# Pacing GpSimd's gathers in the last stage: value rows three at a time, coefficients by the batch, a ring of six rows

## The chip, the cores and the metric

The kernel runs on one core of a Trainium2 chip. The metric is device time in microseconds from launch to end; the numbers given are medians of repeated runs, and one further execution was recorded by the hardware profiler.

## What is computed

A hybrid decoder block on one sequence of 512 tokens, width 1024, one layer:

```python
h = modulate(rms_norm(x, norm1_g), sh1, sc1)
# gated convolution (512 channels) and forgetting attention (8 heads of 64)
x = x + g1 * (concat([y_conv, y_att]) @ w_out)
h2 = modulate(rms_norm(x, norm2_g), sh2, sc2)
x = x + g2 * peer_ffn(h2, ...)

# peer_ffn: 8 heads x 16 experts picked for each token out of 128 x 128 = 16384
u = eu[it]                       # it: (tokens, 128) picked experts
a = gelu(einsum('ckd,cd->ck', u, ht)) * gt
out = einsum('ck,ckd->cd', a, ev[it])
```

The expert part dominates. `expert_u` and `expert_v` hold 16384 rows of 1024 float32 each, 64 MB apiece.

## The kernel before, in words

The weights lie in one HBM tensor, `w_stream`, in chunks of 128 x 1024 float32 (512 KB). 128 chunks hold `expert_u` (from chunk `C_U`), 128 hold `expert_v` (from `C_E`).

The tokens are treated in two halves of 256. Projections use a split of every factor into a high and a low float32r part: ScalarE copies `raw` to `whi`, GpSimd or VectorE subtracts to `wlo`, and TensorE makes three products (lines 1349 to 1351).

**The u stage** (up to about 820 us) streams the 128 `expert_u` chunks for the second half of the tokens. Each chunk's scores for all 128 experts in it are put through gelu into `gout` and stored to the HBM scratch `gelu_spill`. GpSimd computes `wlo` here (line 548). VectorE ranks experts and scatters the gates of the first half into a dense table in HBM.

**The last stage** treats the two halves in different ways at the same time.

- *First half, dense.* For each of 128 steps e, TensorE computes the scores of `expert_u` chunk e again for these 256 tokens (`again`, 24 matmuls, lines 1349 to 1351), ScalarE takes gelu (line 851), VectorE multiplies by the dense gates into `prod` (line 1282, `make_prod`), and TensorE adds `prod` times the `expert_v` chunk to the output in PSUM (`v_tile`, line 1626, recorded as 16 matmuls). SyncE loads 512 KB of `raw` (line 397) and 512 KB of `values_in` (line 403) for each step, and every fourth step 512 KB of gates (line 481). ScalarE copies them (lines 831 and 837); VectorE makes `wlo` (line 1289, `again_lo`).
- *Second half, gathered.* For each of the 256 tokens only the 128 picked experts count. Tokens lie on the partitions in two tiles (t = 0, 1). For slot n = 0 to 127 and tile t, with m = 2n + t, GpSimd issues an indirect DMA that gathers 128 rows of `expert_v` (512 KB, one row for each token) into a ring of row tiles (line 578, `fetch_row`), and another that gathers the 128 gelu values, 4 bytes each, into one column of `coef` (line 584, `fetch_coef`). VectorE multiplies eight columns of coefficients at a time by their gates (line 1295, `scale_coefs`) and adds row tile times coefficient to `acc` (line 1309, `add_rows`).

GpSimd's order is written out by hand: two last `wlo` chunks, a wait for the addresses, `ROWS` = 10 rows, then `ahead` = 16 coefficients, then alternately row m and coefficient m + 6. A row waits only until the tile that it overwrites has been added (`row_added`); a coefficient waits for nothing. VectorE's order is also fixed: in each step e first `make_prod`, then `again_lo`, then the additions due by then, from step 5 on, at `rows_done(e)` slots of 128; a step adds one slot (two rows), and 5 of 123 steps add two (four rows). `dve.drain()` before each slot waits until VectorE's earlier writes are done.

SyncE, ScalarE and TensorE run the last stage in hardware loops (bodies of 8, 4 and 2 steps); GpSimd's and VectorE's code is unrolled. The DMAs of SyncE go through one queue (q1 in the profile), those of GpSimd through another (q0).

Of the kernel before, what the change touches and what calls it, by code (L numbers as in the profile page):

```python
# [22 lines left out]
F32 = mybir.dt.float32  # L23
# [3 lines left out]
ALU = mybir.AluOpType  # L27
# [3 lines left out]
P = 128  # L31
D = 1024
# [7 lines left out]
NK = 128  # L40
# [25 lines left out]

HALF = T // 2
PAIR = TT // 2
ROWS = 10
COEFS = 4  # L70
COEF_RING = 8
BEHIND = 5
# [16 lines left out]
def build(nc, x_t, small, w_fg, sub_keys, w_ada, w_front, out_t):  # L89
# [3 lines left out]
    with ExitStack() as ctx:  # L93
# [3 lines left out]
        def sem(name):  # L97
            return ctx.enter_context(nc.semaphore(name))
# [31 lines left out]
        def at(name, kib, shape, dt):  # L130
            n = 4 if dt != BF16 else 2
            for d in shape[1:]:
                n *= d
            assert area + kib * 1024 + n <= area + AREA, (name, area, kib, n)
            return nc.alloc_sbuf_tensor_at(name, shape, dt, offset=int(area + kib * 1024))
# [76 lines left out]
        prod = at("prod", 4, [P, RING, HALF], F32)  # L212

        value = at("value", 22, [P, PAIRED, D], F32)
        rows = [at(f"rows{m}", (14, 18, 30, 34, 38, 42, 46, 50, 54, 58)[m], [P, D], F32) for m in range(ROWS)]
        acc = at("acc", 86, [P, PAIR, D], F32)
        coef = at("coef", 94, [P, PAIR, P], F32)
        gate_of = at("gate_of", 95, [P, PAIR, P], F32)
# [102 lines left out]
        places_ready = sem("places_ready")  # L321
        row_in = [sem(f"row_in{s}") for s in range(ROWS)]
        coef_in = [sem(f"coef_in{b}") for b in range(COEF_RING)]
        u_lo_ready = sem("u_lo_ready")
        row_added = sem("row_added")
# [195 lines left out]
        def _(pool):  # L521
# [51 lines left out]
            def fetch_row(m):  # L573

                n, t, slot = m // PAIR, m % PAIR, m % ROWS
                if m >= ROWS:
                    pool.wait_ge(row_added, m - ROWS + 1)
                g.indirect_dma_start(rows[slot][:, :], None, w_front.rearrange("c p n -> (c p) n"),  # L578
                                     bass.IndirectOffsetOnAxis(row_at[:, t * P + n:t * P + n + 1], 0))\
                 .then_inc(row_in[slot], 16)  # L580

            def fetch_coef(m):
                n, t = m // PAIR, m % PAIR
                g.indirect_dma_start(coef[:, t, n:n + 1], None,  # L584
                                     gelu_dram.rearrange("e p (t o) -> (e p t) o", o=1),
                                     bass.IndirectOffsetOnAxis(coef_at[:, t * P + n:t * P + n + 1], 0))\
                 .then_inc(coef_in[n // COEFS % COEF_RING], 16)
# [3 lines left out]
            pool.wait_ge(places_ready, 1)  # L591
            for m in range(ROWS):
                fetch_row(m)
            for s in range(RING):
                pool.wait_ge(gelu_stored[s], 16 * (NK // RING + 1))
            ahead = 4 * COEFS
            for m in range(ahead):
                fetch_coef(m)
            for m in range(ROWS, PAIR * NK):
                fetch_row(m)  # L600
                k = m - ROWS + ahead
                if k < PAIR * NK:
                    fetch_coef(k)
# [271 lines left out]
        def _(dve):  # L875
            v = nc.vector
# [182 lines left out]
            for h in range(HEADS + 1):  # L1059
                b = h % 2  # L1060
                if h < HEADS:
# [3 lines left out]
                    for q in range(TT):  # L1065
                        n = (q + 1) * P
# [122 lines left out]
            def weights_normed(pair):  # L1189
                dve.wait_ge(gate_exp, pair + 1)  # L1190
                grouped = picked[:, 2, pair * HALF:(pair + 1) * HALF].rearrange("p (g a) -> p g a", a=TOPK)
                sums, roots = (esum[:, m, pair * PAIR * PH:(pair + 1) * PAIR * PH] for m in range(2))
                v.tensor_reduce(sums, grouped, AX.X, ALU.add)
                dve.drain()
                v.reciprocal(roots, sums)
                dve.drain()
                return v.tensor_tensor(grouped, grouped, roots.unsqueeze(2).to_broadcast([P, PAIR * PH, TOPK]), ALU.mult)
# [76 lines left out]
            def make_prod(e):  # L1274

                g, s = e // GROUP, e % GROUP
                dve.wait_ge(gelu_done, NK + 3 + e)
                if s == 0:
                    dve.wait_ge(gate_in[g % 2], 16 * (g // 2 + 1))
                if e >= PAIRED:  # L1280
                    dve.wait_ge(values_used, e - PAIRED + 1)
                v.tensor_tensor(prod[:, e % PAIRED, :].rearrange("p (b t) -> p b t", t=TOK_BLOCK),  # L1282
                                gout[:, e % RING, :].rearrange("p (b t) -> p b t", t=TOK_BLOCK),
                                gates[:, g % 2, :, s * TOK_BLOCK:(s + 1) * TOK_BLOCK], ALU.mult).then_inc(prod_ready, 1)

            def again_lo(e):

                dve.wait_ge(hi_ready, C_E + e + 1)
                v.tensor_tensor(wlo[:, e % PAIRED, :], raw[:, e % RING, :], whi[:, e % PAIRED, :].bitcast(F32),  # L1289
                                ALU.subtract).then_inc(u_lo_ready, 1)  # L1290

            def scale_coefs(b):
                dve.wait_ge(coef_in[b % COEF_RING], 16 * PAIR * COEFS * (b // COEF_RING + 1))
                some = slice(b * COEFS, (b + 1) * COEFS)
                v.tensor_tensor(coef[:, :, some], coef[:, :, some], gate_of[:, :, some], ALU.mult)
                dve.drain()

            def add_rows(n):

                if n % COEFS == 0:  # L1300
                    scale_coefs(n // COEFS)
                for t in range(PAIR):
                    m = n * PAIR + t
                    dve.wait_ge(row_in[m % ROWS], 16 * (m // ROWS + 1))
                    row, factor = rows[m % ROWS][:, :], coef[:, t, n:n + 1]
                    if n == 0:
                        v.tensor_scalar(acc[:, t, :], row, factor, None, ALU.mult).then_inc(row_added, 1)
                    else:
                        v.scalar_tensor_tensor(acc[:, t, :], row, factor, acc[:, t, :], ALU.mult, ALU.add)\  # L1309
                         .then_inc(row_added, 1)  # L1310

            def rows_done(e):

                return max(0, e - BEHIND) * NK // (NK - BEHIND)

            for e in range(NK):
                make_prod(e)
                if e + PAIRED < NK:
                    again_lo(e + PAIRED)
                if e == 3:  # L1320
                    weights_normed(1)
                    dve.drain()
                    v.tensor_copy(gate_of[:, :, :].rearrange("p t n -> p (t n)"), fetched[2])
                    dve.drain()
                for n in range(rows_done(e), rows_done(e + 1)):
                    dve.drain()
                    add_rows(n)

            for j in range(DK):
                dve.wait_ge(out_done, j // 2 + 1)  # L1330
# [371 lines left out]
```

## Time and profile before

| what | value |
|---|---|
| median of 3 runs | 1760.33 us (1759.59 to 1766.31) |
| profiled execution, its own time | 1761.04 us |
| its span, first to last instruction | 1759.2 us |
| TensorE busy, share of the span | 94% |
| VectorE, ScalarE, GpSimd busy | 67%, 39%, 58% |
| mean granted TensorE clock | 0.963 of full |
| bytes moved by DMA | 441.92 MB, mean 251 GB/s |
| of it by GpSimd's queue q0 | 134.38 MB, 21.0% of the 16 engines' time |

The span is the time in the rows; the profiled execution lasted 1.8 us longer than its span and 0.7 us longer than the median. A recorded matmul's end is modelled, so matmuls overlap in the rows: the distance of their starts tells their pace. "issue" as the reason of an idle time means that the profile shows nothing that the engine waited for; "remote" means that it was released by a semaphore event whose sender the profile does not name.

### The profile page before, as it was taken

The numbers are of one execution on the slowest core, as the hardware profiler recorded it, in microseconds if no ns is written. First come the engines' busy times: TensorE is split into PE (matmuls) and PEld (weight loads), VectorE is DVE, ScalarE is ACT, GpSimd is POOL, SyncE is SP. The second block draws the span as 40 slices with busy tenths as digits, with TensorE's granted clock in tenths as the row PEclk, the third lists the DMA queues.
The fourth block names the chain that finished last, engine by engine and source line by source line (L and its number), as shares of the span: only waits on it lengthen the run. The fifth ranks groups of instructions, "written<-read, shape, count | busy, mean of one in ns | idle before, by whom it ended". The sixth has DMA issues, their size and how long they took to land.

```text
span 1759.2 us, 29269 instructions
## 1 busy us (share of the span) xinstructions
PE 1654.5 (94%) x10186; PEld 1481.8 (84%) x10186; DVE 1172.4 (67%) x1885; ACT 694.6 (39%) x1001; POOL 1024.6 (58%) x714
## 2 busy tenths in 40 slices
PE   6999999999999999999699989999999999998998
PEld 4776667789999999999599878888788888987887
DVE  6585556788969898797265665557556556664566
ACT  3444332335755555544233323323333333332232
POOL 4332114336887777778376666666556666755651
PEclk8899999999999999999799999999999899998999
DMA  7324336224778888888499888888778888987983
GB/s 288 123 74 158 115 109 238 70 80 135 226 232 246 288 251 282 281 289 267 169 337 339 330 306 322 308 333 319 286 293 325 304 336 302 351 297 271 334 287 144
DMA packets 173941, 441.92 MB, mean 251 GB/s; under 512 B 22976, under 2 KB 72256, under 8 KB 173760
## 3 DMA queue, kind: packets, MB, share of 16 engines
q1 hardware_dynamic: 128832, 306.93, 50.8%
q0 software_dynamic: 45056, 134.38, 21.0%
q8 instruction: 22, 0.36, 0.1%
q14 instruction: 31, 0.25, 0.0%
HBM read 405.58 MB, written 35.65 MB: 251 GB/s over the span
## 4 chain that ended last, share of the span: by engine, by line
PE 51%; issue 29%; POOL 17%; DMA 1%; DVE 1%; POOLq 0%; ACT 0%; DVEq 0%; SPq 0%; ACTq 0%
PE ps L1626 26%; POOL wlo L548 16%; PE ps L1351 8%; PE ps L1350 8%; PE ps L1349 8%; PE ps L1418 1%; DMA gelu_spill<-gout 1%; DMA xt<-x_t 0%; POOL alo L567 0%; DVE xt L1334 0%; DVE acc L1309 0%; POOLq L547 0%; POOLq L569 0%; PE ps L1411 0%; PE ps L1410 0%
## 5 line engine op out<-in xcount | busy, mean ns | idle before, releaser
L1349 PE MATMUL ps<-ahi,whi 128*128 128x256 f32 (+1 forms) x2320 | 720.1, 310 | 12.0 <-issue 10.3
L1351 PE MATMUL ps<-ahi,wlo 128*128 128x256 f32 (+1 forms) x2320 | 697.2, 301 | 20.1 <-issue 20.0
L1350 PE MATMUL ps<-alo,whi 128*128 128x256 f32 (+1 forms) x2320 | 695.4, 300 | 21.1 <-issue 20.7
L548 POOL TENSOR_TENSOR wlo<-raw,whi 128x1024 fp32r<-128x1024 f32 x178 | 441.0, 2486 | 358.1 <-ACT whi L615 357.9
L1626 PE MATMUL ps<-prod,value 128*128 128x256 f32 x2048 | 481.1, 385 | 18.6 <-issue 17.9
L1351 PEld LDWEIGHTS ps<-ahi,wlo 128*128 128x128 f32 x2320 | 452.2, 195 | 40.3 <-issue 29.3
L1350 PEld LDWEIGHTS ps<-alo,whi 128*128 128x128 f32 x2320 | 452.6, 195 | 32.8 <-issue 19.6
L1349 PEld LDWEIGHTS ps<-ahi,whi 128*128 128x128 f32 x2320 | 452.4, 195 | 31.8 <-issue 18.4
L578 POOL DMA_INDIRECT rows<-w_stream,row_at x256 | 304.9, 1191 | 259.7 <-DVE acc L1309 161.0
L1626 PEld LDWEIGHTS ps<-prod,value 128*128 128x128 f32 x2048 | 385.3, 193 | 77.4 <-issue 30.6
L1309 DVE SCALAR_TENSOR_TENSOR acc<-rows,coef,acc 128x1024 f32<-128x1024 f32 x254 | 315.1, 1281 | 12.5 <-issue 1.7
L584 POOL DMA_INDIRECT coef<-gelu_spill,coef_at x256 | 266.8, 1042 | 78.0 <-issue 78.0
L1282 DVE TENSOR_TENSOR prod<-gout,gates 128x256 f32<-128x256 f32 x128 | 54.6, 427 | 332.4 <-ACT gout L851 235.2
L837 ACT ACTIVATE value<-values_in 128x1024 f32<-128x1024 f32 x128 | 135.4, 1058 | 269.0 <-PE ps L1626 141.9
L615 ACT ACTIVATE whi<-raw 128x1024 fp32r<-128x1024 f32 x176 | 185.2, 1054 | 38.8 <-DMA raw<-w_stream 27.0
L1289 DVE TENSOR_TENSOR wlo<-raw,whi 128x1024 fp32r<-128x1024 f32 x126 | 154.4, 1226 | 52.1 <-ACT whi L831 32.5
L851 ACT ACTIVATE gout<-ps 128x256 f32<-128x256 f32 x128 | 49.0, 383 | 353.3 <-remote 210.0
L831 ACT ACTIVATE whi<-raw 128x1024 fp32r<-128x1024 f32 x128 | 134.2, 1049 | 0.0
L788 ACT ACTIVATE gout<-ps 128x256 f32<-128x256 f32 x125 | 47.9, 383 | 158.7 <-PE ps L1351 158.4
L930 DVE SCALAR_TENSOR_TENSOR adasum<-ada,silu,adasum 128x1024 f32<-128x1024 f32 x41 | 61.7, 1504 | 15.9 <-DMA ada<-w_ada 12.9
L1238 DVE TENSOR_TENSOR gblock<-gblock,ps 128x512 f32<-128x512 f32 x64 | 41.1, 684 | 23.4 <-ACT gblock L812 23.3
L1232 DVE TENSOR_TENSOR onehot<-same_key,ps 128x1024 fp32r<-128x1024 bf16 x32 | 39.1, 1222 | 2.4
(218 smaller groups left out, 1238.4 us busy)
## 6 DMA issues: line engine op xcount, KB each, us to landing
raw<-w_stream SPq DMA_DIRECT2D x304, 512.0 KB
values_in<-w_stream SPq DMA_DIRECT2D x128, 512.0 KB
ada<-w_ada SPq DMA_DIRECT2D x48, 512.0 KB, 5.1
gelu_spill<-gout SPq DMA_DIRECT2D x128, 128.0 KB, 4.1
gate_spill<-gblock SPq DMA_DIRECT2D x8, 2048.0 KB, 8.9
gates<-gate_spill SPq DMA_DIRECT2D x32, 512.0 KB
rows<-w_stream,row_at POOLq DMA_INDIRECT x256
coef<-gelu_spill,coef_at POOLq DMA_INDIRECT x256
```

The costliest lines, as they stand in the source:

```text
L548: g.tensor_tensor(wlo[:, s, :], raw[:, s, :], whi[:, s, :].bitcast(F32), ALU.subtract)\
L578: g.indirect_dma_start(rows[slot][:, :], None, w_front.rearrange("c p n -> (c p) n"), bass.IndirectOffsetOnAxis(row_at[:, t * P + n:t * P ...
L584: g.indirect_dma_start(coef[:, t, n:n + 1], None, gelu_dram.rearrange("e p (t o) -> (e p t) o", o=1), bass.IndirectOffsetOnAxis(coef_at[:, ...
L615: a.activation(whi[:, slot, :], raw[:, slot, :], ACT.Copy).then_inc(hi_ready, 1)
L831: a.activation(whi[:, s % PAIRED, :], raw[:, s, :], ACT.Copy).then_inc(hi_ready, 1)
L837: a.activation(value[:, s % PAIRED, :], values_in[:, s, :], ACT.Copy).then_inc(values_ready, 1)
L1289: v.tensor_tensor(wlo[:, e % PAIRED, :], raw[:, e % RING, :], whi[:, e % PAIRED, :].bitcast(F32), ALU.subtract).then_inc(u_lo_ready, 1)
L1309: v.scalar_tensor_tensor(acc[:, t, :], row, factor, acc[:, t, :], ALU.mult, ALU.add)\
L1349: mm(out, shi, mhi, start=n == 0, stop=False)
L1350: mm(out, shi, mlo, start=False, stop=False)
L1351: last = mm(out, slo, mhi, start=False, stop=n == len(pairs) - 1)
L1626: last = mm(ps[:, j // 2, j % 2 * HALF:(j % 2 + 1) * HALF], value[:, slot, column(j)], prod[:, slot, :], start=False, stop=final, skip_gro ...
```

## The change

Five things change.

1. The ring of row tiles has 6 places, not 10.
2. Before row m is asked for, GpSimd also waits until row m - 3 has landed in full (`row_in` at 16 times the uses of its place).
3. Before the first coefficient of a batch of eight is asked for, GpSimd waits until all eight of the batch before have landed.
4. `ahead` is written `2 * PAIR * COEFS`, which is 16 as before (`4 * COEFS`).
5. VectorE adds single rows: `rows_done` counts rows of 256, and each row has its own `drain`. From step 5 on a step adds two rows, and 10 of 123 steps add three.

```diff
-ROWS = 10
+ROWS = 6
+IN_FLIGHT = 3
...
             def fetch_row(m):
                 n, t, slot = m // PAIR, m % PAIR, m % ROWS
                 if m >= ROWS:
                     pool.wait_ge(row_added, m - ROWS + 1)
+                if m >= IN_FLIGHT:
+                    landed = m - IN_FLIGHT
+                    pool.wait_ge(row_in[landed % ROWS], 16 * (landed // ROWS + 1))
...
             def fetch_coef(m):
                 n, t = m // PAIR, m % PAIR
+                b = n // COEFS - 1
+                if m % (PAIR * COEFS) == 0 and b >= 0:
+                    pool.wait_ge(coef_in[b % COEF_RING], 16 * PAIR * COEFS * (b // COEF_RING + 1))
...
-            ahead = 4 * COEFS
+            ahead = 2 * PAIR * COEFS
...
-            def add_rows(n):
-                if n % COEFS == 0:
+            def add_row(m):
+                n, t = m // PAIR, m % PAIR
+                if m % (PAIR * COEFS) == 0:
                     scale_coefs(n // COEFS)
-                for t in range(PAIR):
-                    m = n * PAIR + t
-                    dve.wait_ge(row_in[m % ROWS], 16 * (m // ROWS + 1))
...
             def rows_done(e):
-                return max(0, e - BEHIND) * NK // (NK - BEHIND)
+                return max(0, e - BEHIND) * PAIR * NK // (NK - BEHIND)
...
-                for n in range(rows_done(e), rows_done(e + 1)):
+                for m in range(rows_done(e), rows_done(e + 1)):
                     dve.drain()
-                    add_rows(n)
+                    add_row(m)
```

## Rows read from the trace of the kernel before

**Rows 1.** The page's chain that ended last, shares of the span.
```profile
PE 51%; issue 29%; POOL 17%; DMA 1%; DVE 1%; POOLq 0%; ACT 0%; DVEq 0%; SPq 0%; ACTq 0%
```

**Rows 2.** The chain in order of time: start us, us, what; three of its steps.
```profile
867.10 3.46 PE ps L1626 x16
873.43 3.46 PE ps L1626 x16
879.76 3.46 PE ps L1626 x16
```

**Rows 3.** Busy time by stretch: us, PE, PEld, DVE, ACT, POOL (x count), clock, DMA share, GB/s.
```profile
865.00:960.00 95.00, 95.00 (x603) 88.83 (x602) 58.00 (x62) 35.99 (x46) 59.44 (x51) 1.00 0.88 317
960.00:1745.00 785.00, 732.03 (x4345) 664.24 (x4343) 457.25 (x470) 254.85 (x325) 486.43 (x436) 0.96 0.83 306
...
434.00:780.00 346.00, 346.00 (x2886) 346.00 (x2885) 302.55 (x442) 196.77 (x296) 268.58 (x110) 1.00 0.83 260
```

**Rows 4.** Waits between 900 and 1740 us: who waited for whom, total us, times, longest.
```profile
DVE prod L1282 <- ACT gout L851: 210.3, 51, 12.5
ACT gout L851 <- remote: 191.5, 33, 12.5
POOL rows L578 <- DVE acc L1309: 159.3, 34, 7.0
...
DVE acc L1309 <- issue: 1.7, 4, 0.4
```

**Rows 5.** TensorE's timeline around 1013 us: start, us, instruction, idle before.
```profile
1013.28 0.38 PE L1626 MATMUL ps<-prod,value 128*128 128x256 f32 x1 [0.62 <-issue]
1014.02 0.38 PE L1349 MATMUL ps<-ahi,whi 128*128 128x256 f32 x1 [0.36 <-issue]
1014.75 0.28 PE L1350 MATMUL ps<-alo,whi 128*128 128x256 f32 x1 [0.35 <-issue]
```

**Rows 6.** GpSimd's timeline in the episode near 1134 us.
```profile
1133.05 0.95 POOL L578 DMA_INDIRECT rows<-w_stream,row_at  x1 [0.31 <-issue]
1134.30 0.94 POOL L584 DMA_INDIRECT coef<-gelu_spill,coef_at  x1 [0.30 <-issue]
1141.68 1.74 POOL L578 DMA_INDIRECT rows<-w_stream,row_at  x1 [6.44 <-DVE acc L1309]
```

**Rows 7.** The same episode by single microseconds, columns as in rows 3.
```profile
1135.00:1136.00 1.00, 0.09 (x1) 0.11 (x2) 0.00 (x0) 0.00 (x0) 0.24 (x1) 1.00 0.68 221
...
1137.00:1138.00 1.00, 0.68 (x6) 0.68 (x6) 0.14 (x1) 0.55 (x2) 0.00 (x0) 1.00 0.19 74
1138.00:1139.00 1.00, 1.00 (x8) 1.00 (x7) 0.48 (x2) 1.00 (x2) 0.00 (x0) 0.67 0.00 0
```

**Rows 8.** The start of the gathers in stretches of 10 us, columns as in rows 3.
```profile
824.00:834.00 10.00, 10.00 (x59) 9.17 (x58) 1.65 (x2) 5.37 (x6) 7.70 (x8) 1.00 0.98 363
834.00:844.00 10.00, 3.68 (x11) 2.22 (x10) 0.00 (x0) 0.00 (x0) 7.55 (x8) 0.70 0.88 355
844.00:854.00 10.00, 2.05 (x5) 1.44 (x5) 1.72 (x2) 1.33 (x2) 7.74 (x8) 0.50 0.03 2
854.00:864.00 10.00, 6.80 (x25) 5.69 (x24) 2.96 (x6) 2.38 (x3) 0.57 (x1) 0.61 0.37 122
```

**Rows 9.** GpSimd's timeline there: third and tenth row, first and sixteenth coefficient.
```profile
823.85 0.94 POOL L578 DMA_INDIRECT rows<-w_stream,row_at  x1 [0.31 <-issue]
...
832.90 0.94 POOL L578 DMA_INDIRECT rows<-w_stream,row_at  x1 [0.30 <-issue]
834.14 0.95 POOL L584 DMA_INDIRECT coef<-gelu_spill,coef_at  x1 [0.30 <-issue]
...
852.87 1.70 POOL L584 DMA_INDIRECT coef<-gelu_spill,coef_at  x1 [0.30 <-issue]
```

**Rows 10.** The page's groups of the gathers and the additions: busy, mean ns, idle before.
```profile
L578 POOL DMA_INDIRECT rows<-w_stream,row_at x256 | 304.9, 1191 | 259.7 <-DVE acc L1309 161.0
...
L1309 DVE SCALAR_TENSOR_TENSOR acc<-rows,coef,acc 128x1024 f32<-128x1024 f32 x254 | 315.1, 1281 | 12.5 <-issue 1.7
L584 POOL DMA_INDIRECT coef<-gelu_spill,coef_at x256 | 266.8, 1042 | 78.0 <-issue 78.0
```

**Rows 11.** VectorE's timeline: a `wlo`, the pair of additions behind it.
```profile
1017.72 1.23 DVE L1289 TENSOR_TENSOR wlo<-raw,whi 128x1024 fp32r<-128x1024 f32 x1 [0.52 <-ACT whi L831]
1019.04 2.48 DVE L1309 SCALAR_TENSOR_TENSOR acc<-rows,coef,acc 128x1024 f32<-128x1024 f32 x2
```

**Rows 12.** GpSimd's timeline beside it: a gather that overlaps an addition.
```profile
1020.59 1.74 POOL L578 DMA_INDIRECT rows<-w_stream,row_at  x1 [6.34 <-DVE acc L1309]
```

More of the change, by code:

```diff
@@ L214, in build @@
         value = at("value", 22, [P, PAIRED, D], F32)
-        rows = [at(f"rows{m}", (14, 18, 30, 34, 38, 42, 46, 50, 54, 58)[m], [P, D], F32) for m in range(ROWS)]
+        rows = [at(f"rows{m}", 38 + 4 * m, [P, D], F32) for m in range(ROWS)]
         acc = at("acc", 86, [P, PAIR, D], F32)
@@ L1296, in scale_coefs @@
                 dve.drain()
-            def add_rows(n):
-                if n % COEFS == 0:
+            def add_row(m):
+                n, t = m // PAIR, m % PAIR
+                if m % (PAIR * COEFS) == 0:
                     scale_coefs(n // COEFS)
-                for t in range(PAIR):
-                    m = n * PAIR + t
-                    dve.wait_ge(row_in[m % ROWS], 16 * (m // ROWS + 1))
[L1305 to L1310, printed above, removed]
+                dve.wait_ge(row_in[m % ROWS], 16 * (m // ROWS + 1))
+                row, factor = rows[m % ROWS][:, :], coef[:, t, n:n + 1]
+                if n == 0:
+                    v.tensor_scalar(acc[:, t, :], row, factor, None, ALU.mult).then_inc(row_added, 1)
+                else:
+                    v.scalar_tensor_tensor(acc[:, t, :], row, factor, acc[:, t, :], ALU.mult, ALU.add)\
+                     .then_inc(row_added, 1)
             def rows_done(e):
-                return max(0, e - BEHIND) * NK // (NK - BEHIND)
+                return max(0, e - BEHIND) * PAIR * NK // (NK - BEHIND)
             for e in range(NK):
```

## The prediction

> **What bounds the kernel now.** I read the page's chain first: half of it is TensorE, but 29% is "issue", time in which nothing visible was waited for [rows 1]. The chain in order of time shows what a step of the last stage costs when nothing disturbs it: the v_tile pieces begin 6.33 us apart [rows 2]. A step has 24 + 16 = 40 recorded matmuls. So the stretch table can be turned into steps: from 865 to 960 us 603 matmuls are 15.1 steps, which at 6.33 us is 95.4 us against 95 measured, no loss. From 960 to 1745 us 4345 matmuls are 108.6 steps, 687.6 us of work in 785 us: 97 us are lost (some records can be missing, so this is an upper estimate) [rows 3].
>
> What is the loss? Not late rows: VectorE waited 1.7 us in all before its additions. The waits run the other way, GpSimd for VectorE, VectorE for ScalarE's gelu, and that one for something unnamed, in pieces of up to 12.5 us [rows 4]. TensorE's own timeline in such a piece shows single matmuls 0.7 us apart, idle "issue" between them, where 0.12 us is their undisturbed distance (24 of them take 2.87 us, 6.33 less 3.46) [rows 2, 5]. TensorE gets its instructions late. I call this an episode.
>
> When does an episode end? Near 1134 us GpSimd issues its last gathers at 1133.05 and 1134.30, then finds the ring full and waits 6.4 us for VectorE, which itself stands behind TensorE [rows 6]. In the microsecond from 1137 the DMA share falls to 0.19 and TensorE is back at 6 matmuls, with 8 in the next, when the DMA engines are empty [rows 7]. It recovers when the gathers have drained.
>
> Are bytes the cause? The start of the gathers says no. GpSimd issues ten rows without a wait and then sixteen coefficients, up to 852.87 [rows 9]. From 844 to 854 us the DMA engines are 3% busy, yet TensorE issues 5 matmuls in 10 us, while GpSimd issues coefficient after coefficient [rows 8]. Before the gathers, at the same DMA share of 0.83, TensorE was busy 346 of 346 us [rows 3]. So the trigger is GpSimd's gather traffic, and its end is a pause of GpSimd. The clock adds to it: it was granted at 0.5 (1.2 GHz) after TensorE had fallen idle and stayed there past its return [rows 8].
>
> The Trainium skill ("Runtime: NRT & Kernel Launch", section "Instruction fetch mechanics") says that each engine fetches blocks of 256 instructions through its own DMA queue and that crossing a block is mostly hidden. By that rule the episodes would cost nearly nothing and pacing gathers would give nothing; here single matmuls stand 0.7 us apart [rows 5], so the measurement decides against "hidden".
>
> **Part 1: the row wait.** When does row m - 3 land? In the episode above the row issued at 1133.05 is in by 1138.0, when the DMA share is zero: at most 4.95 us [rows 6, 7]. Three rows earlier means, at GpSimd's fastest, three pairs of row and coefficient, 3 x (0.95 + 0.94 + 0.61) = 7.5 us [rows 6]. So in the steady stage the wait is satisfied before it is reached. Bounds: 0 where the row takes 4.95 us, and a wait of 3.6 us if under load it took 11.1 us, as the burst at the start allows (the tenth row was issued at 832.90, and its traffic is gone by 844) [rows 8, 9]. I take 0, since steady traffic is nearest to the row of 1133.
>
> **Part 2: the coefficient wait.** Once for eight rows, 30 times in the loop. The last coefficient of a batch was issued 2.5 us before the next one's turn, since a row stands between. The one issued at 1134.30 was in by 1138.0, at most 3.7 us [rows 6, 7]; landing behind a row gives 4.95. Wait: 1.2 to 2.45 us, or 0 if it lands sooner. On GpSimd the next row and seven coefficients are queued behind it, and VectorE waits for those rows. GpSimd's budget for eight rows, four steps, is 25.3 us. It spends 8 x (1.191 + 1.042) + 16 x 0.30 = 22.7 us [rows 6, 10], and with the wait 23.9 to 25.1. It fits, just. From 960 to 1745 it was idle 785 - 486 - 436 x 0.30 = 168 us [rows 3]; 30 waits take 37 to 74 of that. I cost it at nothing. The cover is the ring: six rows are three steps, 19 us ahead, less 5 us to land.
>
> **Part 3: the start.** This is where the change bites. Now 834 to 864 us hold 41 matmuls, one step, 6.5 us of work in 30: 23.5 us lost [rows 8]. After: three rows by 823.85 as now, the other three as fast as their third predecessors land, 5 us each at most, so the sixth at 828.9; coefficients start near 830.2, 1.25 us apart. The eighth goes at 838.9 and is in by 842.6. There GpSimd now stops until it has landed; nothing is in flight, and by rows 6 and 7 TensorE then recovers. The second eight run on to about 853, as before, but GpSimd's long waits for VectorE, the mark of an episode, come 34 times in 840 us, once in 25 us [rows 4], and the second eight take 10 us. So TensorE suffers from 834 to about 843, 9 of the 23.5 us: **14 us gained**. Bounds: 23.5 if no episode starts at all, 0 if the second eight start a new one at once.
>
> **Part 4: episodes later.** They begin while GpSimd issues without pause and end when the ring blocks it. A forced pause once in 25 us could end an episode early; but GpSimd, held back, then has more free places to fill during the next. The same number of gathers at the same latency is in flight on average. I take 0; bounds from half the 97 us gained to 30 lost.
>
> **Part 5: VectorE.** Two added rows start 1.20 us apart as a pair (2.48 less 1.28), and 1.28 + 0.09 with a drain between (the 0.09 from the end of the `wlo` at 1018.95 to 19.04) [rows 10, 11]: 0.17 x 128 = 22 us more. VectorE is busy 457 of 785 us [rows 3], and its rows are not on the chain: 0. Without that cover it would be 22. Three rows in the heaviest step, not four, saves 1.2 us five times, hidden as well. The ring's size alone changes nothing steady: a full ring admits as many rows as VectorE frees.
>
> Overlaps with additions stretch a gather: 1.74 us beside one, 0.95 without [rows 6, 11, 12]. With single rows GpSimd meets the same additions. The Trainium skill ("SBUF — State Buffer", the section on who interferes with whom) says that a VectorE operation with two SBUF inputs locks GpSimd out of the shared port; by it the stretched gathers stay as they are, and were all rows stretched, the batch would be 8 x (1.74 + 1.04) + 4.8 = 27.0 us, which is the slow rival below.
>
> **Sum.** 1759.2 - 14 + 0 = 1745.2 us span, plus the 1.8 us around it: 1747.0. The profiled execution stands 0.7 above the median, so 1746.
>
> **Rivals.** *No change, 1760:* the row wait never binds, and the second eight coefficients start a new episode. For it: one coefficient after another sufficed to keep TensorE down. Against: each pause in the trace brought it back.
>
> *Episodes shortened, 1700:* the pauses cut half of the 97 us: 1746 - 48 = 1698. For it: every episode ends with a pause of GpSimd, and the stretch to 960 us, at the same traffic, lost nothing. Against: the mean number in flight stays. Its limit, all 97 and 9 more at the start, is 1640.
>
> *GpSimd sets the pace, 1785:* if the batch wait exceeds 25.3 - 22.7 = 2.6 us, the rows come late, and VectorE, which takes instructions in order, delays `prod` and so v_tile. With a wait of a whole landing, 4.95 us, it is 27.7 us for four steps, 2.4 x 31 = 74 us; half of that, since TensorE's own episodes leave time to catch up, less 14: +23, so 1783 to 1785. For it: a margin of 2.6 us at most, stretched gathers. Against: GpSimd has 168 us idle.
>
> **How the numbers follow.** Forecast (1738 to 1751) 0.36, no change 0.18, episodes shortened 0.24, GpSimd's pace 0.22. A measurement can tell 0.5%, about 9 us. Under 1751.5: 0.30 from the forecast, 0.24 from the third case, 0.54 in all. Within: 0.06 and 0.16, 0.22. Slower: 0.22, and 0.02 from the bad edge of no change. The range reaches from the shortened episodes' middle, 1695, to 1790; what lies outside is deeper gain or a full 74 us.
>
> **What would show it.** A new wait of `coef` L584 for a landing, 30 of about 1 to 2.5 us; almost none on `rows` for one; matmuls between 844 and 854 near 60, not 5. From 960 on, a loss near 97 us with its episodes. I am wrong if VectorE's additions show idle time for DMA (pace), or if TensorE's "issue" idle falls widely in the steady stage.

## The result, and the profile after

The change made the kernel faster by 1.6%: 1729.2 us median against 1759.2, ratio 0.984 (0.980 to 0.988). Two more comparisons of the same two kernels gave 0.997 (0.993 to 1.002) and 0.986 (0.980 to 0.992). The times of either kernel spread over 20 to 40 us from one execution to the next, so a ratio is known to about half a per cent only. The ratios here leave out every execution more than 1.5% above the fastest of its kernel; with all of them the medians give 0.983, 0.992 and 0.991 for the three comparisons, and below 1.001 for e2, 0.982 for e3, 1.001 for e9 and 0.993 for e18. I had forecast 14 us, 0.8%; the first comparison showed 30.

The first profile of the changed kernel belongs to an execution of 1750 us, longer than the ten timed ones, so I read a second one, of 1723.2 us (span 1721.4). Lines of the page's parts 1, 4 and 5:

```profile
PE 1637.4 (95%) x10186; PEld 1470.4 (85%) x10186; DVE 1181.1 (69%) x1885; ACT 694.6 (40%) x1001; POOL 1027.0 (60%) x714
...
PE 51%; issue 29%; POOL 17%; DMA 1%; DVE 1%; POOLq 0%; SPq 0%; ACT 0%; DVEq 0%; ACTq 0%
...
L591 POOL DMA_INDIRECT coef<-gelu_spill,coef_at x256 | 283.7, 1108 | 166.8 <-DMA coef<-gelu_spill,coef_at 97.0
L1315 DVE SCALAR_TENSOR_TENSOR acc<-rows,coef,acc 128x1024 f32<-128x1024 f32 x254 | 326.3, 1285 | 82.7 <-DMA rows<-w_stream,row_at 56.5
L582 POOL DMA_INDIRECT rows<-w_stream,row_at x256 | 291.1, 1137 | 145.0 <-issue 78.3
```

The chain's shares are those of [rows 1]. Against [rows 10] two waits are new. GpSimd stands 97 us before coefficients for a landing, and VectorE stands 56.5 us before additions for rows; before the change it stood there 12.5 us in all, for whatever reason. The waits between 900 and 1640 us say it by number:

```profile
POOL coef L591 <- DMA coef<-gelu_spill,coef_at: 86.8, 24, 5.2
...
DVE acc L1315 <- DMA rows<-w_stream,row_at: 43.6, 29, 3.9
POOL rows L582 <- DVE acc L1315: 37.9, 10, 6.4
...
POOL rows L582 <- DMA rows<-w_stream,row_at: 5.3, 9, 1.9
```

A coefficient wait lasts 86.8 / 24 = 3.6 us. The row wait binds 9 times for 5.3 us in all. The stretches at the start of the gathers, in the columns of [rows 8]:

```profile
824.00:834.00 10.00, 10.00 (x62) 9.25 (x61) 3.26 (x4) 6.86 (x8) 4.94 (x5) 1.00 0.97 366
834.00:844.00 10.00, 10.00 (x66) 9.39 (x65) 2.95 (x6) 2.80 (x4) 7.17 (x8) 1.00 0.95 368
844.00:854.00 10.00, 10.00 (x66) 9.36 (x65) 5.22 (x7) 4.27 (x6) 6.06 (x6) 1.00 0.49 158
854.00:864.00 10.00, 7.27 (x40) 6.27 (x39) 0.22 (x1) 1.03 (x3) 5.65 (x6) 0.93 0.52 167
```

Where [rows 8] has 59, 11, 5 and 25 matmuls there are 62, 66, 66 and 40. The episode is not cut short: it does not begin until the last of these rows. GpSimd's timeline there:

```profile
825.15 1.75 POOL L582 DMA_INDIRECT rows<-w_stream,row_at  x1 [1.05 <-DMA rows<-w_stream,row_at]
828.67 0.93 POOL L582 DMA_INDIRECT rows<-w_stream,row_at  x1 [1.77 <-DMA rows<-w_stream,row_at]
831.55 0.93 POOL L582 DMA_INDIRECT rows<-w_stream,row_at  x1 [1.94 <-DMA rows<-w_stream,row_at]
...
846.19 0.94 POOL L591 DMA_INDIRECT coef<-gelu_spill,coef_at  x1 [2.88 <-DMA coef<-gelu_spill,coef_at]
```

Four pauses of 1 to 3 us break the start. One number more of the later stage: TensorE's own idle time for "issue" before a matmul, between 900 and 1640 us, is 44.6 us before and 44.2 us in this profile. The later episodes cost as much as they did.

**A measure for all runs.** An undisturbed step is 40 matmuls in 6.33 us. So a stretch's matmul count tells the time lost in it: 76 - n x 6.33 / 40 for 824 to 900 us ("start"), 740 - n x 6.33 / 40 for 900 to 1640 ("later"). The first gather is issued between 817.7 and 825.8 us, so the start is good to a microsecond or two (e12 is an exception, told there). The kernel before lost 23.9 and 87.4 us:

```profile
824.00:900.00 76.00, 58.53 (x329) 52.28 (x328) 24.04 (x30) 23.23 (x29) 40.35 (x38) 0.84 0.65 240
900.00:1640.00 740.00, 693.84 (x4124) 630.50 (x4123) 435.80 (x446) 242.44 (x308) 478.13 (x429) 0.96 0.86 316
```

| run | change against the kernel before | ratio (95%) | start n, us lost | later n, us lost |
|---|---|---|---|---|
| before | | | 329, 23.9 | 4124, 87.4 |
| first comparison | changed kernel | 0.984 (0.980 to 0.988) | 455, 4.0 | 4082, 94.0 |
| e1 | changed kernel | 0.997 (0.993 to 1.002) | 449, 4.9 | 4165, 80.9 |
| e2 | row wait for the first ten | 1.007 (1.000 to 1.013) | 371, 17.3 | 4231, 70.4 |
| e3 | row wait | 0.988 (0.978 to 0.997) | 367, 17.9 | 4434, 38.3 |
| e4 | coefficient wait | 1.023 (1.015 to 1.032) | 397, 13.2 | 4003, 106.5 |
| e5 | row wait, one coefficient pause | 0.986 (0.979 to 0.992) | 383, 15.4 | 4268, 64.6 |
| e6 | changed, no coefficient wait | 0.984 (0.979 to 0.989) | 419, 9.7 | 4172, 79.8 |
| e7 | both waits | 1.011 (1.007 to 1.016) | 369, 17.6 | 3970, 111.7 |
| e8 | ring of six | 0.996 (0.991 to 1.001) | 364, 18.4 | 4089, 92.9 |
| e9 | single rows in place of pairs | 1.004 (1.001 to 1.008) | 333, 23.3 | 4138, 85.2 |
| e10 | changed, ring of ten | 0.999 (0.995 to 1.004) | 420, 9.5 | 4188, 77.2 |
| e11 | 16 of 256 coefficients | 0.952 (0.946 to 0.958) | 359, 19.2 | 4681, -0.8 |
| e12 | narrow rows | 1.005 (0.999 to 1.010) | 277, 32.2 | 4205, 74.6 |
| e13 | changed kernel | 0.986 (0.980 to 0.992) | 445, 5.6 | 4062, 97.2 |
| e14 | changed, no row wait | 1.004 (0.999 to 1.009) | 396, 13.3 | 4081, 94.2 |
| e15 | as e6 | 0.986 (0.981 to 0.991) | 413, 10.6 | 4276, 63.3 |
| e16 | as e6, two in flight | 1.029 (1.025 to 1.034) | 436, 7.0 | 3910, 121.2 |
| e17 | the parts that help | 0.979 (0.974 to 0.983) | 450, 4.8 | 4274, 63.6 |
| e18 | as e6, four in flight | 0.988 (0.983 to 0.993) | 438, 6.7 | 4235, 69.8 |

The later column comes from one execution each and spreads by some 16 us for one kernel (94.0, 80.9, 97.2; 79.8, 63.3). I lean on the ratios for that stage, and on the column only where it differs by more. Runs of one group were timed on one chip beside each other (e1 to e4, e5 to e8, e9 to e12, e13 to e16, e17 and e18), and inside a group medians can be compared as well.

### The profile page after: what moved, and what is told of

It reads as the page before. It is cut to its first block, busy times and chain, and to the rows that moved or that the text cites. A ratio compares the mean times of both kernels' runs of the same rounds, so it can differ in the third digit from the quotient of the medians.

```text
span 1748.3 us, 29647 instructions
## 1 busy us (share of the span) xinstructions
PE 1650.3 (94%) x10186; PEld 1477.2 (84%) x10186; DVE 1183.0 (68%) x1885; ACT 695.1 (40%) x1001; POOL 1024.0 (59%) x714
## 4 chain that ended last, share of the span: by engine, by line
PE 91%; issue 4%; DVE 3%; DMA 1%; DVEq 0%; ACT 0%; SPq 0%; ACTq 0%
PE ps L1632 26%; PE ps L1355 18%; PE ps L1357 18%; PE ps L1356 18%; PE ps L1599 2%; DVE adasum L937 1%; PE ps L1484 1%; PE ps L1502 1%; PE ps L1566 1%; PE ps L1424 1%; DMA ada<-w_ada 1%; PE ps L1493 0%; DMA xt<-x_t 0%; DVE sqsum L902 0%; PE ps L1396 0%
## 5 line engine op out<-in xcount | busy, mean ns | idle before, releaser
L1356 PE MATMUL ps<-alo,whi 128*128 128x256 f32 (+1 forms) x2320 | 692.0, 298 | 13.2 <-issue 12.9
L1355 PEld LDWEIGHTS ps<-ahi,whi 128*128 128x128 f32 x2320 | 447.8, 193 | 33.0 <-issue 19.4
L582 POOL DMA_INDIRECT rows<-w_stream,row_at x256 | 285.8, 1116 | 174.5 <-DVE acc L1315 83.4
L591 POOL DMA_INDIRECT coef<-gelu_spill,coef_at x256 | 286.5, 1119 | 161.7 <-DMA coef<-gelu_spill,coef_at 91.5
L1315 DVE SCALAR_TENSOR_TENSOR acc<-rows,coef,acc 128x1024 f32<-128x1024 f32 x254 | 326.3, 1285 | 46.2 <-DMA rows<-w_stream,row_at 22.1
L1296 DVE TENSOR_TENSOR wlo<-raw,whi 128x1024 fp32r<-128x1024 f32 x126 | 154.6, 1227 | 50.0 <-ACT whi L838 32.2
L1245 DVE TENSOR_TENSOR gblock<-gblock,ps 128x512 f32<-128x512 f32 x64 | 41.1, 684 | 23.4 <-ACT gblock L819 23.3
```

The source lines that it names most:

```text
L591: g.indirect_dma_start(coef[:, t, n:n + 1], None, gelu_dram.rearrange("e p (t o) -> (e p t) o", o=1), bass.IndirectOffsetOnAxis(coef_at[:, ...
L1355: mm(out, shi, mhi, start=n == 0, stop=False)
L1356: mm(out, shi, mlo, start=False, stop=False)
```

## The experiments

### e1, the changed kernel again

> The changed kernel once more, for a second profile and a second measure of the ratio. Theory S (start): the gain is the episode at the start of the gathers, 23.8 us of late matmuls in the profile of before and none between 825 and 860 us in that of after; the later stage keeps its loss. Then this profile shows again no starved stretch before 860 us, a first step of the last stage at 6.3 us, and a later loss of 80 to 100 us; the ratio is 0.985 to 0.989. Theory P (pauses): the coefficient wait shortens the later episodes; then the later loss is under 75 us and the ratio near 0.98.

The first starved stretch comes after 854 us and is short, later loss 80.9 us: theory S by the profile. The ratio, 0.997, is closer to 1 than either theory said.

### e2, the row wait at the start alone

```diff
+IN_FLIGHT = 3
 (in fetch_row, ring of ten)
+                if m >= IN_FLIGHT and m < ROWS:
+                    landed = m - IN_FLIGHT
+                    pool.wait_ge(row_in[landed % ROWS], 16 * (landed // ROWS + 1))
```

> The kernel before with one thing added: among the first ten rows each waits until the third before it has landed; the later rows and all coefficients wait for nothing new. Theory S: no starved stretch at the start, 20 us gained, ratio 0.987 to 0.990. Theory P: at most 14 us at the start, since the sixteen coefficients still come without a pause; ratio 0.992 to 1. A rival, C (coefficients): the starved stretch stays, because coefficients one after another are what starves TensorE; ratio 1.

Ratio 1.007: theory S missed, and rival C, that the coefficients starve TensorE, came nearest. The stretches show why.

```profile
844.00:854.00 10.00, 10.00 (x66) 9.28 (x65) 1.84 (x3) 2.39 (x3) 7.56 (x9) 1.00 0.66 262
854.00:864.00 10.00, 4.41 (x10) 2.37 (x9) 2.18 (x4) 0.00 (x0) 7.56 (x9) 0.61 0.32 105
```

The rows no longer start an episode, but the sixteen coefficients behind them do, from 854 us on, and GpSimd issues them without a pause. Rows are not the only trigger.

### e3, the row wait for all rows

```diff
+                if m >= IN_FLIGHT:
+                    landed = m - IN_FLIGHT
+                    pool.wait_ge(row_in[landed % ROWS], 16 * (landed // ROWS + 1))
```

> The kernel before with the row wait for all 256 rows and a ring of ten, no coefficient wait. Theory S: the wait is satisfied before it is reached once the stage runs, so the same as with the start alone, ratio 0.987 to 0.990, GpSimd waiting for a row's landing under 5 us in all after 900 us. Theory P: as the run with the start alone; no more.

The start is as in e2 (367 matmuls against 371), yet the ratio is 0.988, and the two intervals don't meet. The medians are 1700.8 and 1733.5 us, 33 us apart, and the later column is 32 us apart. So the row wait helps later too, where I had costed it at nothing. Between 900 and 1640 us it binds 16 times, for 9.1 us:

```profile
POOL rows L582 <- DMA rows<-w_stream,row_at: 9.1, 16, 1.9
POOL coef L588 <- DMA rows<-w_stream,row_at: 3.0, 10, 0.3
```

(I read the second row, 0.3 us each, as the same wait seen from the instruction behind it; this is not shown.)

### e4, the coefficient wait alone

```diff
+                b = n // COEFS - 1
+                if m % (PAIR * COEFS) == 0 and b >= 0:
+                    pool.wait_ge(coef_in[b % COEF_RING], 16 * PAIR * COEFS * (b // COEF_RING + 1))
```

> The kernel before with the coefficient wait alone, ten rows at once at the start. My prediction's account: TensorE starves from 834 us and recovers in the pause between the two eights of coefficients, near 843 us: 14 us gained, ratio 0.992. Theory S: the ten rows start the episode; the pause may or may not end it, 0 to 14 us; the later stage as before: 0.992 to 1. Theory P: 14 us at the start and 10 to 30 later, ratio 0.975 to 0.986.

The start goes as my prediction's account had it: an episode from 835 us, then a pause of 3.76 us before the ninth coefficient, and TensorE back within it. Some ten us are gained there (13.2 lost, not 23.9). But the ratio is 1.023: the later stage loses more than that. GpSimd's timeline at the pause:

```profile
848.23 0.94 POOL L587 DMA_INDIRECT coef<-gelu_spill,coef_at  x1 [3.76 <-DMA coef<-gelu_spill,coef_at]
```

### e5, row wait and one coefficient pause

As e3, and in `fetch_coef`:

```diff
+                b = n // COEFS - 1
+                if m == PAIR * COEFS:
+                    pool.wait_ge(coef_in[b % COEF_RING], 16 * PAIR * COEFS * (b // COEF_RING + 1))
```

> The kernel before (ring of ten, pairs added) with the row wait for all rows and the coefficient wait once only, between the first and the second eight at the start. Theory A, formed on the first four runs: the start needs both waits (rows at once start the episode, sixteen coefficients at once do too), 19 us; later the row wait helps and the coefficient wait harms. Then no starved stretch before 870 us, a later loss as with the row wait alone (30 to 50 us), ratio 0.970 to 0.982. Rival R (run to run): the good result of the row wait alone was chance; then 0.985 to 0.995.

Theory A missed: 0.986 lies in rival R's range. Both pauses are there at the start, and still 15.4 us are lost. The episode only comes later, from 872 us on:

```profile
874.00:884.00 10.00, 2.02 (x7) 1.82 (x8) 1.05 (x2) 1.33 (x2) 6.75 (x8) 0.63 0.72 211
884.00:894.00 10.00, 8.09 (x37) 7.03 (x36) 7.34 (x8) 3.45 (x4) 5.77 (x5) 0.69 0.75 246
```

GpSimd's timeline tells e5 (first two lines) from the changed kernel (last three, from e1):

```profile
857.46 0.94 POOL L591 DMA_INDIRECT coef<-gelu_spill,coef_at  x1 [3.54 <-DMA coef<-gelu_spill,coef_at]
...
881.94 0.95 POOL L591 DMA_INDIRECT coef<-gelu_spill,coef_at  x1 [0.30 <-issue]
...
846.19 0.94 POOL L591 DMA_INDIRECT coef<-gelu_spill,coef_at  x1 [2.88 <-DMA coef<-gelu_spill,coef_at]
...
860.32 0.94 POOL L591 DMA_INDIRECT coef<-gelu_spill,coef_at  x1 [0.30 <-issue]
867.61 1.93 POOL L582 DMA_INDIRECT rows<-w_stream,row_at  x1 [6.35 <-DVE acc L1315]
```

With ten places GpSimd issues 20 gathers in a row behind the pause; with six the full ring stops it after 12. So the start takes three things: the row wait, the coefficient pause and the ring of six. All runs with the three lose 4.0 to 5.6 us there (both profiles of the changed kernel, e13, e17); with both waits and a ring of ten it is 15.4, 17.6 and 9.5 (e5, e7, e10).

### e6, the changed kernel without its coefficient wait

```diff
-                if m % (PAIR * COEFS) == 0 and b >= 0:
-                    pool.wait_ge(coef_in[b % COEF_RING], 16 * PAIR * COEFS * (b // COEF_RING + 1))
```

> The changed kernel without its coefficient wait: ring of six, row wait, single rows. Theory A: the start's episode comes back with the sixteen coefficients (15 to 19 us), but GpSimd no longer stands 90 us in coefficient waits and VectorE's waits for rows fall from 52 us to under 15: the later loss goes from 70 to 90 us down to 30 to 50; ratio 0.983 to 0.993, at or below the changed kernel's. Rival B (ring): the ring of six is what makes rows late; VectorE's waits stay above 30 us and the ratio is 1 to 1.01.

0.984, as good as the changed kernel. The start loses 5 us more. The later loss that theory A gave, 30 to 50 us, did not come (79.8).

### e7, both waits, ring of ten, pairs

```diff
 e3's edit and e4's edit together
```

> The kernel before with both waits, a ring of ten and pairs added: the changed kernel but for ring and single rows. Theory A: no starved stretch at the start, coefficient waits of 3 to 4 us each as in the changed kernel; VectorE's waits for rows nearly vanish since ten rows cover them, but the later loss stays at 70 to 95 us because TensorE's episodes, not rows, make it: ratio 0.985 to 1. Rival B (ring): the ring of six costs the 50 us of waiting; with ten the ratio is 0.965 to 0.98.

1.011, worse than both said. The nearest run is e5, which differs in the thirty later coefficient waits alone and was timed on the same chip: 1730.5 us against 1765.7. So with a ring of ten these waits cost 35 us, 2%.

### e8, the ring of six alone

```diff
-ROWS = 10
+ROWS = 6
```

> The kernel before with a ring of six rows and nothing else. Theory A: six rows at once are fewer than ten, but the sixteen coefficients follow sooner: the start's episode comes anyway, within 5 us of the same length; later the ring is full in either case; ratio 0.995 to 1.005. Rival B (ring): rows come late, VectorE waits over 20 us, ratio over 1.01.

0.996, as theory A had it; no row in its profile shows VectorE waiting for rows. At the start 18.4 us are lost, 5.5 less than with ten.

### e9, single rows alone

```diff
-                for n in range(rows_done(e), rows_done(e + 1)):
+                for m in range(rows_done(e), rows_done(e + 1)):
                     dve.drain()
-                    add_rows(n)
+                    add_row(m)
```

> The kernel before with VectorE's part of the change alone: single rows, each with its drain; ring of ten, no new waits. My prediction's account: hidden, ratio 1 (0.995 to 1.005). Rival V (VectorE): with at most three rows in a step the places of the ring come free more evenly, GpSimd's runs are shorter, and some of the changed kernel's gain is from here: 0.985 to 0.994.

1.004 (1.001 to 1.008): no gain from here. A small loss is not sure: the medians are 1750.3 and 1749.1 us.

### e10, the changed kernel with a ring of ten

```diff
-ROWS = 6
+ROWS = 10
```

> The changed kernel with a ring of ten for six; both waits and single rows stay. Theory F (free places): a held-back GpSimd leaves places free, and TensorE's starved stretch lasts until it has filled them; ten places give longer ones, as both waits with pairs did (1.011). And ten rows at the start put the coefficients 10 us later, and their starved stretch comes back. Ratio 1.003 to 1.015. Rival V (VectorE): single rows made the difference between 1.011 and the changed kernel; then 0.985 to 0.997.

0.999, between the two forecasts. Part of it is the start: with ten rows first, 9.5 us are lost there, not 4 to 5.6.

### e11, without the coefficient gathers

```diff
                 k = m - ROWS + ahead
-                if k < PAIR * NK:
-                    fetch_coef(k)
```

> The kernel before with only the first sixteen of 256 coefficient gathers; the other columns of coefficients are zero, so that part of the sum is left out, all else runs. They move 0.03% of the bytes. If bytes in flight make the episodes, they stay: later loss 60 to 97 us, ratio 0.97 to 1. If it is GpSimd's uninterrupted run of gathers, of whatever size, the loss nearly vanishes: GpSimd is busy half as long, 0.94 to 0.96; the start's stretch stays in both cases.

(The run also sets the other coefficient columns to zero and lets VectorE multiply them without a wait, so its output is not the kernel's.) One stretch of 740 us:

```profile
900.00:1640.00 740.00, 740.00 (x4681) 691.09 (x4680) 496.59 (x505) 278.78 (x350) 315.98 (x237) 1.00 0.94 349
```

TensorE is busy 740 of 740 us at full clock, though the DMA engines move more per microsecond than in any other run (349 GB/s). What is gone is 240 tiny gathers, and with them every long run: no more than four gathers follow each other without a pause. GpSimd is busy 316 us there, not 478.

### e12, rows an eighth as wide

```diff
-                g.indirect_dma_start(rows[slot][:, :], None, w_front.rearrange("c p n -> (c p) n"),
+                g.indirect_dma_start(rows[slot][:, 0:P], None, w_front.rearrange("c p n -> (c p) n"),
```

> The kernel before with value rows gathered 128 columns wide, not 1024; the other columns are left out of the sum (they are zero), the number of gathers is the same and their bytes an eighth. If bytes make the episodes, the later loss falls under 20 us and the start's stretch shrinks: 0.92 to 0.945. If it is the run of gathers of whatever size, the loss stays over 50 us and the ratio is 0.97 to 1.

The counterpart: the DMA share falls to 0.53, and nothing is gained, 1.005. One thing disturbs the comparison. To make the columns that are not gathered zero, VectorE clears the ring before it hands out the addresses, and the gathers begin at 831.0 us, not 821.2. TensorE stands meanwhile (first line below: 11 matmuls where [rows 8] has 59), before any gather and at a DMA share of 0.08. By these 48 matmuls the run carries some 8 us, 0.4%, of its own, and its start column is not comparable. Its later loss, 74.6 us, is within the spread of the kernel before.

```profile
824.00:834.00 10.00, 3.30 (x11) 2.56 (x10) 8.72 (x13) 1.33 (x2) 2.73 (x2) 0.74 0.08 21
...
900.00:1640.00 740.00, 697.31 (x4205) 635.16 (x4203) 440.86 (x453) 246.80 (x314) 488.44 (x436) 0.97 0.53 187
...
1250.00:1252.00 2.00, 1.03 (x4) 0.30 (x2) 0.00 (x0) 0.00 (x0) 1.39 (x3) 1.00 0.03 4
...
1258.00:1260.00 2.00, 2.00 (x10) 2.00 (x11) 1.06 (x2) 1.99 (x3) 0.00 (x0) 0.50 0.00 0
```

In the third row an episode runs with the DMA engines 3% busy while GpSimd issues; in the last GpSimd has stopped, and TensorE is back, at half its clock.

### e13 to e15, the two waits within the changed kernel, on one chip

e13 is the changed kernel. e14 takes its row wait out, e15 its coefficient wait (the edit of e6).

```diff
 e14:
-                if m >= IN_FLIGHT:
-                    landed = m - IN_FLIGHT
-                    pool.wait_ge(row_in[landed % ROWS], 16 * (landed // ROWS + 1))
```

> The changed kernel a third time, as the measure for the three beside it. Its first two ratios were 0.984 and 0.997; between them, 0.985 to 0.995, is what I expect here.

> The changed kernel without its row wait: ring of six, coefficient wait, single rows. Theory D (duty): TensorE starves when GpSimd issues without rest; the row wait spreads its gathers though it waits for little, above all at the start, where its removal brings the starved stretch back, cut to some 10 us by the pause between the eights. Then the later loss rises above that of the changed kernel and the ratio is 1.005 to 1.02. Rival N (nothing): the wait binds for 6 us in 780 and only the start changes: 6 to 10 us, 0.99 to 1.

> The changed kernel without its coefficient wait once more, now beside the changed kernel. Theory D: the pauses it takes from GpSimd make the runs between them longer, so they are worth nothing later, and they spare the start 6 us: within 0.5% of the changed kernel, 0.983 to 0.993. Rival: the coefficient wait harms by 2% as it did with a ring of ten; then this one is 0.97 to 0.98 where the changed kernel is 0.99.

0.986, 1.004 and 0.986; the medians are 1734.7, 1757.5 and 1727.5 us, and 1750.7 for the kernel before. Without the row wait the whole gain is gone, 23 us by the medians and 31 by the ratios, of which the start shows 13.3 - 5.6 = 8. The later columns of e13 and e14 (97.2 and 94.2) don't show the rest; but the profiled execution of e13 took 1753.3 us, 19 more than its median, so its column stands too high. The coefficient wait is worth nothing within what can be told.

### e16, two rows in flight

Against e6:

```diff
-IN_FLIGHT = 3
+IN_FLIGHT = 2
```

> The changed kernel without its coefficient wait and with two rows in flight for three. A row lands in 5 to 6 us, two in flight give a row every 2.8 us where 3.2 is the need. Theory D: GpSimd now waits for a landing before most rows, the gathers come evenly and TensorE starves less: later loss under 40 us, ratio 0.965 to 0.98. Rival L (late rows): GpSimd has no reserve, VectorE waits over 50 us for rows and TensorE with it: 0.99 to 1.02.

1.029, rival L, and beyond it.

```profile
DVE acc L1313 <- DMA rows<-w_stream,row_at: 309.5, 151, 5.2
POOL rows L582 <- DMA rows<-w_stream,row_at: 156.0, 72, 4.1
```

GpSimd waits 72 times for a landing, VectorE 151 times for a row. What does TensorE wait for between 900 and 1640 us? First the four lines of its matmuls in the kernel before, then the two in e16; there are no others:

```profile
PE ps L1351 <- issue: 14.7, 22, 1.5
PE ps L1626 <- issue: 12.6, 26, 1.0
PE ps L1350 <- issue: 12.1, 21, 1.2
PE ps L1349 <- issue: 5.2, 12, 1.1
...
PE ps L1630 <- DVE prod L1287: 78.2, 34, 6.4
PE ps L1630 <- issue: 0.5, 1, 0.5
```

The later episodes are gone: 0.5 us for "issue", not 44.6. What is lost instead, 121.2 us, is TensorE standing for `prod` behind VectorE's late additions. So theory D was right in its mechanism and rival L in the price.

This run separates two readings that e11 left together. Count the gathers that follow each other with less than 0.6 us between them. I call that an unbroken run. In the 740 us the kernel before issues 427 gathers, 371 of them in unbroken runs of ten or more. e16 issues 402, nearly as many and half of them tiny, in runs of at most 8, and e11 issues 236 in runs of at most 4. Neither has a later episode. Both keep one long run at the start, of 18 gathers in e16 and 26 in e11, and there an episode comes (7.0 and 19.2 us lost). So an episode needs a long run, and neither the number of gathers nor the tiny ones by themselves suffice. One doubt stays: in e16 TensorE stands 78 us for `prod`, and a late instruction could hide behind such a wait.

### e17, the parts that help

```diff
-ROWS = 10
+ROWS = 6
+IN_FLIGHT = 3
 (in words:)
+ the row wait of e3, the one coefficient pause of e5; pairs stay
```

> Ring of six, the row wait, pairs added, and the coefficient wait once only, between the first and second eight. From the parts: the start as in the changed kernel (first eight steps 5 us over their 6.33, not 24), the later stage as with the row wait and no coefficient wait (0.986 with its start stretch of 10 us; 6 us less of that), and 0.4% less for pairs instead of single rows: ratio 0.976 to 0.983. Rival: the parts do not add, the run-to-run spread of the later episodes hides them: 0.983 to 0.99.

0.979 (0.974 to 0.983), as forecast from the parts: 1700.9 us against 1734.5 on that chip. The changed kernel had 0.984, 0.997 and 0.986 in its three comparisons, so this is probably faster than the changed kernel too, but the two were not timed on the same chip.

### e18, four rows in flight

Against e6:

```diff
-IN_FLIGHT = 3
+IN_FLIGHT = 4
```

> The changed kernel without its coefficient wait and with four rows in flight for three, so that the row wait acts at the start and practically never later. Theory D: the few waits that bind catch GpSimd exactly when its gathers pile up, and without them the later loss is that of the kernel before: 0.994 to 1.003. Rival N: only the start counts; then it is within 0.4% of the run with three in flight, 0.983 to 0.990.

0.988, in rival N's range. Between 900 and 1640 us the wait binds only five times, and yet no loss against three in flight can be told. But the medians, 1722.6 against 1734.5 us, are at 0.993, between N and D, so the case is not closed.

```profile
POOL rows L582 <- DMA rows<-w_stream,row_at: 1.5, 5, 0.3
```

## Why the prediction was wrong in size

**The cause of the loss: right, and now tested.** The prediction took TensorE's late instructions for the loss and GpSimd's gathers for the trigger, not their bytes, and a pause of GpSimd for the end. e11 and e12 show the first from both sides: no loss at a DMA share of 0.94 once 240 tiny gathers are gone, most of the loss (74.6 us of 87.4) at 0.53 with all gathers there. e16 shows the second: with nearly all gathers there but no run longer than 8, TensorE's "issue" idle is 0.5 us.

**Part 3, the start: right place, wrong size, wrong detail.** I took 14 us, with the episode beginning at 834 us and ending in the pause between the two eights. With the coefficient wait alone it went so (e4, 11 us). In the changed kernel the row wait's pauses at 825 to 831 us and the coefficient pause at 846 us kept the long episode from beginning, and the ring of six stopped GpSimd after 860 us. 23.9 less 4.0 to 5.6 is 18 to 20 us, within my bound of 23.5. No part does it alone: 17.9 us are lost with the row wait (e3), 13.2 with the coefficient wait (e4), 18.4 with the ring (e8), and 15.4 with the two waits but ten places (e5). The prediction gave the ring no part in it.

**Part 1, the row wait: the step that failed.** "I take 0" was right by the waits, 5.3 us in 740, and wrong by the time: without it the changed kernel gains nothing (e14). I counted how long a wait lasts, and not the run of gathers that it breaks; and at the start I left its effect to the other wait. Five pairs of runs differ by this wait, and it gains 1.2 to 1.9% in each: before and e3, e2 and e3, e4 and e7, e8 and e6 (which also add single rows), e14 and e13. Between e2 and e3, whose starts are alike, it is 33 us of the later stage; 376 gathers stand in runs of ten or more in the one, 234 in the other.

**Part 2, the coefficient wait: mis-sized and costed wrongly.** It lasts 3.6 us where it binds, not 1.2 to 2.45; with the 2.5 us that I had between the last issue and the wait, a landing takes some 6.1 us and not 4.95 (an estimate). Why, no run shows. Costed at nothing, it cost 2.3% alone (e4) and 2.0% beside the row wait (e7 against e5), both with a ring of ten. Within the changed kernel, with a ring of six, it was worth nothing (e13 against e15).

**Part 4, later episodes: 0 was about right for the sum, and the reason was not.** The later loss is 94.0, 80.9 and 97.2 us against 87.4. I took 0 because as many gathers are in flight on average; by e16 their number is not what decides. That the row wait's help and the coefficient wait's harm cancel fits e3, e4 and e14, but was not measured as such. My other reason, that a held-back GpSimd finds more free places, fits e5 and the start, and e4 and e7; it was not tested by itself in the later stage.

**Part 5, VectorE: right.** e9 gives 1.004, and the ring by itself (e8) 0.996.

**The pace rival** was half right. VectorE did wait for rows, 43.6 us in 740, the sign by which I had said I would be wrong; but no cost of it is seen. In the profile of e13 it waited 1.7 us, and the later loss was larger, 97.2 us against 80.9. With two rows in flight the rival came fully true (e16).

The mean of the three ratios, 0.989, is 19 us, which is what the start shows. That the other 10 us of the first comparison's 30 are spread between executions is likely and not shown.

**Open.** How a long run of gathers keeps TensorE idle: the trace says "issue" and no more, and that the instructions arrive late is a reading of it. Why a few bound waits are worth 1.9% with a ring of ten (e3) while going from three to four in flight changes little with a ring of six (e15, e18). The loss does not follow the number of gathers in long runs: in e18 412 of 433 stand in runs of ten or more, and 69.8 us are lost, not 87.4. With one profile of each I can't tell the length of episodes from chance. No kernel here has both short runs of gathers and rows that come in time.

## What to carry to other kernels

When an engine shows "issue" idle, count its instructions in short stretches and look for what another engine does in the same stretch; here GpSimd's long unbroken runs of gathers counted, and their bytes did not. Break the burst at the start of a gather phase into groups with a landing between, and leave it few free places to run into. Be wary of a periodic wait in a queue that has little time to spare: GpSimd and its 0.30 us gaps fill some 80% of the 740 us, and the wait cost 2% with a ring of ten. A wait's worth can't be read from how long it binds: some 5 us of waiting decided 1.8%, so take it out and time it. And when a run is slower, ask anew what the engine waited for: in e16 the old loss had gone and another had taken its place.

## What was not expected of the hardware

- Taking out 240 gathers of 128 values of 4 bytes, 0.12 MB of 442, made the kernel 84 us faster (4.8% of 1749 us, e11).
- With runs of gathers no longer than 8, TensorE's idle time for "issue" fell from 44.6 to 0.5 us in 740, though 402 gathers were issued and not 427 (e16).
- The DMA engines sustained 349 GB/s over 740 us beside a TensorE that was never idle (e11).
- With all rows gathered an eighth as wide, the time did not change (1.005), though 117 MB of 134 were gone from GpSimd's queue (e12).
